# Expert loop with its loads reordered, the gate map stored in another layout, and the table casts spread differently

### What does this kernel compute?

```python
def peer_mixer(xn, w_query, sub_keys, u_tab, v_tab):
    q = (xt @ w_query).reshape(t, 8, 2, 64)
    s = jnp.einsum('thkd,hknd->thkn', q, sub_keys)       # scores against 2 x 128 sub keys
    vals, idx = lax.top_k(s, 16)
    cand = vals[:, :, 0, :, None] + vals[:, :, 1, None, :]
    best, pos = lax.top_k(cand.reshape(t, 8, 256), 16)   # 16 of 16384 experts per head
    expert = i1 * 128 + i2
    gate = jax.nn.softmax(best, axis=-1)
    ...
    a = jnp.einsum('cd,ced->ce', xb, u_tab[eb])
    w = gb * jax.nn.gelu(a, approximate=False)
    return jnp.einsum('ce,ced->cd', w, v_tab[eb])
```

### Which lines change?

Three things change. The map `wdr` has the axes block of tokens, second key, first key, token, so that a store writes 8 KB in a row for each partition, and VectorE reads its gates as four rows of 128. The loop's loads are issued in another order: each one stands at the step at which its buffer comes free. Eight casts leave the first stage (the norm): attention has 36 of them in place of 30, and the projection stage 12 in place of 10.

```diff
--- before.py
+++ after.py
@@ -70,7 +70,7 @@
     hs = nc.dram_tensor("hs", [T, D], F32, kind="Internal").ap()
     xts = nc.dram_tensor("xts", [NCH, 128, 8, 512], BF16, kind="Internal").ap()
     scs = nc.dram_tensor("scs", [T, 2048], F32, kind="Internal").ap()
-    wdr = nc.dram_tensor("wdr", [NCH, 128, 128, 512], BF16, kind="Internal").ap()
+    wdr = nc.dram_tensor("wdr", [NCH, 4, 128, 128, 128], BF16, kind="Internal").ap()
     w_in_v = w_in.rearrange("(k p) n -> p k n", p=128)
 
     with contextlib.ExitStack() as st:
@@ -302,7 +302,6 @@
                                 outer(e, "ca2_step", 2 * i, CA2[:, 4 * i:4 * i + 4], 4 * i, 1, 9, Q4, Cre, Q5, Cim, ALU.add, pt1, pt2)
                             e.wait_ge(sem("ca2_step"), 16)
                             phases(e, "phase1_step", 1)
-                            convert(e, 0, 8)
                             e.wait_ge(sem("w_u_in"), 128)
 
                         @block.tensor
@@ -568,7 +567,7 @@
                             e.wait_ge(sem("u_psum"), 16)
                             load_rows(e, w_gl, w_glu.rearrange("(k p) n -> p k n", p=128), 4, "w_gl_in")
                             e.wait_ge(sem("U_in3"), 128)
-                            convert(e, 8, 18)
+                            convert(e, 0, 10)
 
 
             wgrp2 = sbuf(s1, "wgrp2", [128, 2, 8, 512], BF16)
@@ -594,7 +593,7 @@
                         load_rows(e, w_sb, w_s5b.rearrange("(k p) n -> p k n", p=128), 4, "w_sb_in")
                         load_group(e, 0)
                         load_group(e, 1)
-                        convert(e, 18, 24)
+                        convert(e, 10, 16)
 
                     @block.tensor
                     def _(e):
@@ -738,7 +737,7 @@
                             e.wait_ge(sem("bm_in%d" % (a % 2)), 16 * (a // 2 + 1))
                             e.tensor_tensor(out=BMa[a % 2], in0=BMa[a % 2], in1=maskt[:], op=ALU.add).then_inc(sem("bm_done"), 1)
                             if a >= 1:
-                                convert(e, 24 + 10 * (a - 1), 24 + 10 * a)
+                                convert(e, 16 + 12 * (a - 1), 16 + 12 * a)
 
                     @block.tensor
                     def _(e):
@@ -894,7 +893,7 @@
                         load_rows(e, w_o, w_out.rearrange("(k p) n -> p k n", p=128), 8, "w_o_in")
                         load_rows(e, wq, w_pq.rearrange("(k p) n -> p k n", p=128), 8, "wq_in")
                         e.dma_start(out=sk.rearrange("p h n -> p (h n)"), in_=skbd).then_inc(sem("sk_in"), 16)
-                        convert(e, 54, 64)
+                        convert(e, 52, 64)
                         for m in range(32):
                             n, c = m // 4, m % 4
                             cs_ = slice(c * 512, (c + 1) * 512)
@@ -1062,7 +1061,7 @@
             xc = [sbuf(s2, "xc%d" % i, [128, 8, 512], BF16) for i in range(2)]
             ug = [sbuf(s2, "ug%d" % i, [128, 8, 256], BF16) for i in range(4)]
             vg = [sbuf(s2, "vg%d" % i, [128, 4, D], BF16) for i in range(4)]
-            wg = [sbuf(s2, "wg%d" % i, [128, 4, 512], BF16) for i in range(3)]
+            wg = [sbuf(s2, "wg%d" % i, [128, 4, 4, 128], BF16) for i in range(3)]
             gl = [sbuf(s2, "gl%d" % i, [128, 512], BF16) for i in range(3)]
             hh = [sbuf(s2, "hh%d" % i, [128, 8, 512], BF16) for i in range(2)]
             acc = sbuf(s2, "acc", [128, 4, D])
@@ -1130,7 +1129,8 @@
                 if S % 8 == 0 and S >= 16:
                     e.wait_ge(sem("pv_psum"), S - 8)
                 e.wait_ge(sem("gl_done"), S + 1)
-                e.tensor_tensor(out=hh[S // 8 % 2][:, S % 8, :], in0=gl[S % 3][:], in1=wg[q % 3][:, S % 4, :], op=ALU.mult).then_inc(sem("hm_done"), 1)
+                e.tensor_tensor(out=hh[S // 8 % 2][:, S % 8, :].rearrange("p (b t) -> p b t", b=4), in0=gl[S % 3][:].rearrange("p (b t) -> p b t", b=4),
+                                in1=wg[q % 3][:, :, S % 4, :], op=ALU.mult).then_inc(sem("hm_done"), 1)
 
             def v_dve(e, V):
                 tb, dh = V % 8 // 2, V % 2
@@ -1367,8 +1367,7 @@
                         e.wait_ge(sem("w_evac"), 32 * (b + 1))
                         for d in range(ND):
                             i1s = slice(d * 128 // ND, (d + 1) * 128 // ND)
-                            e.dma_start(out=wdr[b // 4, i1s, :, (b % 4) * 128:(b % 4 + 1) * 128].rearrange("a p t -> p a t"),
-                                        in_=stage[:, i1s, :]).then_inc(sem("w_st"), 16)
+                            e.dma_start(out=wdr[b // 4, b % 4, :, i1s, :], in_=stage[:, i1s, :]).then_inc(sem("w_st"), 16)
 
             def front_dve(e, S):
                 for b, p in front(S):
@@ -1380,25 +1379,34 @@
             with nc.Block() as block:
                 @block.sync
                 def _(e):
+
+
                     e.wait_ge(sem("uv_cast"), 16 * 64)
-                    for q in range(NSTEP // 4):
-                        c, qc = q // 32, q % 32
-                        if qc == 0:
-                            if c >= 2:
-                                e.wait_ge(sem("a_psum"), 128 * (c - 1))
-                            e.dma_start(out=xc[c % 2][:], in_=xts[c]).then_inc(sem("xc_in%d" % (c % 2)), 16)
-                        for G in (2 * q, 2 * q + 1):
+                    for T in range(-8, NSTEP):
+                        if T % 128 == 108 or T == -8:
+                            c = (T + 20) // 128
+                            if c < NCH:
+                                if c >= 2:
+                                    e.wait_ge(sem("a_psum"), 128 * (c - 1))
+                                e.dma_start(out=xc[c % 2][:], in_=xts[c]).then_inc(sem("xc_in%d" % (c % 2)), 16)
+                        if T % 2 == 0 and 0 <= (T + 6) // 2 < NSTEP // 2:
+                            G = (T + 6) // 2
                             if G >= 4:
                                 e.wait_ge(sem("a_psum"), 2 * (G - 3))
                             e.dma_start(out=ug[G % 4][:].rearrange("p k n -> p (k n)"), in_=udr[(G % 64) * 128:(G % 64 + 1) * 128, :]).then_inc(sem("ug_in%d" % (G % 4)), 16)
-                        if q >= 4:
-                            e.wait_ge(sem("pv_psum"), 8 * (q // 2 - 1))
-                        e.dma_start(out=vg[q % 4][:].rearrange("p a d -> p (a d)"), in_=vdr[qc * 128:(qc + 1) * 128, :]).then_inc(sem("vg_in%d" % (q % 4)), 16)
-                        if qc == 0:
-                            e.wait_ge(sem("w_st"), 16 * ND * 4 * (c + 1))
-                        if q >= 3:
-                            e.wait_ge(sem("hm_done"), 4 * (q - 2))
-                        e.dma_start(out=wg[q % 3][:], in_=wdr[c, 4 * qc:4 * qc + 4].rearrange("a p t -> p a t")).then_inc(sem("wg_in%d" % (q % 3)), 16)
+                        if T % 4 == 1 and (T + 7) // 4 < NSTEP // 4:
+                            q = (T + 7) // 4
+                            if q % 32 == 0:
+                                e.wait_ge(sem("w_st"), 16 * ND * 4 * (q // 32 + 1))
+                            if q >= 3:
+                                e.wait_ge(sem("hm_done"), 4 * (q - 2))
+                            e.dma_start(out=wg[q % 3][:], in_=wdr[q // 32, :, :, 4 * (q % 32):4 * (q % 32) + 4, :].rearrange("b p a t -> p b a t")).then_inc(sem("wg_in%d" % (q % 3)), 16)
+                        if T % 8 == 1 and T >= 1:
+                            g = (T - 1) // 8
+                            if g >= 2:
+                                e.wait_ge(sem("pv_psum"), 8 * (g - 1))
+                            for q in (2 * g, 2 * g + 1):
+                                e.dma_start(out=vg[q % 4][:].rearrange("p a d -> p (a d)"), in_=vdr[(q % 32) * 128:(q % 32 + 1) * 128, :]).then_inc(sem("vg_in%d" % (q % 4)), 16)
                     for tb in range(4):
                         e.wait_ge(sem("out_st%d" % tb), 16 * NCH)
```

### What did one profiled run look like?

How to read it: one execution, slowest core, us unless ns; L and a number is a source line. 1 busy time by engine, 2 the same in 40 slices (tenths; PEclk the granted TensorE clock), 3 DMA queues, 4 the chain that set the end, 5 groups by cost and what they waited for, 6 DMA issues and landing times.

```text
span 4128.1 us, 47032 instructions; the slowest of 8 cores (4100.6 to 4128.1 us)
## 1 busy us (share of the span) xinstructions
PE 2807.5 (68%) x13972; PEld 1310.8 (32%) x14224; DVE 2146.7 (52%) x5992; ACT 1071.5 (26%) x1773; POOL 283.3 (7%) x376
## 2 busy tenths in 40 slices
PE   1142965555598412277797787897787897788988
PEld 0111432222243111133343343343343343334433
DVE  7824234544322199975665665675565664222222
ACT  1110244444224222331231232232231232111111
POOL 7500120100220000000000000000000000000000
PEclk9765986677798655588998898899898998899999
DMA  3559978870695403256446455446556445554443
GB/s 79 77 92 120 121 95 95 105 82 1 100 141 194 168 26 87 74 182 195 152 164 203 155 204 188 159 166 202 166 191 204 154 153 183 178 185 187 153 179 138
DMA packets 453063, 587.92 MB, mean 142 GB/s; under 512 B 295120, under 2 KB 378192, under 8 KB 429776
## 3 DMA queue, kind: packets, MB, share of 16 engines
q1 hardware_dynamic: 150224, 398.66, 26.8%
q0 software_dynamic: 39424, 119.12, 19.7%
q10 hardware_dynamic: 263168, 67.11, 6.7%
HBM read 561.34 MB, written 176.16 MB: 179 GB/s over the span
## 4 chain that ended last, share of the span: by engine, by line
PE 36%; DMA 10%; ACTq 9%; DVE 6%; issue 3%; ACT 1%; SPq 0%; DVEq 0%; POOL 0%; POOLq 0%
PE P L1116 19%; PE P L1104 16%; ACTq L1370 9%; DMA wg<-wdr 8%; PE P L1317 2%; DVE acc L1143 1%; DMA wdr<-stage 1%; DMA acc<-hs 1%; DVE o L1301 0%; DVE o L1303 0%; DMA s_sb<-scs 0%; DVE o L1306 0%; ACT stage L1327 0%; DVE idxu L1164 0%; SPq L1396 0%
## 5 line engine op out<-in xcount | busy, mean ns | idle before, releaser
L1116 PE MATMUL P<-vg,hh 128*128 128x512 bf16 x3982 | 1028.3, 401 | 383.4 <-DVE acc L1143 375.0
L1104 PE MATMUL P<-xc,ug 128*128 128x512 bf16 x4017 | 993.2, 388 | 4.2 <-issue 0.2
L1124 ACT ACTIVATE gl<-P 128x512 bf16<-128x512 f32 x512 | 303.1, 597 | 1773.6 <-PE P L1104 1355.0
L1133 DVE TENSOR_TENSOR hh<-gl,wg 128x512 bf16<-128x512 bf16 x512 | 213.5, 417 | 916.0 <-DMA wg<-wdr 526.0
L1116 PEld LDWEIGHTS P<-vg,hh 128*128 128x128 bf16 x4096 | 398.4, 101 | 840.5 <-issue 476.4
L1104 PEld LDWEIGHTS P<-xc,ug 128*128 128x128 bf16 x4096 | 411.4, 101 | 519.1 <-issue 68.0
L1143 DVE TENSOR_TENSOR acc<-P,acc 128x512 f32<-128x512 f32 x512 | 351.4, 686 | 184.7 <-PE P L1116 157.4
L1317 PE MATMUL P<-o 128*128 128x128 bf16 x2048 | 210.3, 241 | 210.4 <-DVE o L1306 135.2
L1327 ACT CAST stage<-P 128x512 bf16<-128x512 f32 x512 | 288.2, 584 | 187.2 <-PE P L1317 102.0
L1317 PEld LDWEIGHTS P<-o 128*128 128x128 bf16 x2048 | 160.8, 106 | 311.5 <-issue 227.7
L1306 DVE TENSOR_TENSOR o<-o,itg 128x4096 bf16<-128x4096 bf16 x64 | 145.9, 2279 | 0.0
(11 more groups left out here) (253 smaller groups left out, 3030.0 us busy)
## 6 DMA issues: line engine op xcount, KB each, us to landing
ug<-udr SPq DMA_DIRECT2D x256, 512.0 KB, 7.5
vg<-vdr SPq DMA_DIRECT2D x128, 1024.0 KB, 9.2
wdr<-stage ACTq DMA_DIRECT2D x64, 1024.0 KB, 18.3
wg<-wdr SPq DMA_DIRECT2D x128, 512.0 KB, 10.3
udr<-peer_u POOLq DMA_DIRECT2D x32, 1024.0 KB, 51.8
vdr<-peer_v POOLq DMA_DIRECT2D x32, 1024.0 KB, 61.0
scs<-w_ga SPq DMA_DIRECT2D x16, 1024.0 KB, 5.0
s_sb<-scs POOLq DMA_DIRECT2D x16, 1024.0 KB, 6.2
```

The costliest lines, as they stand in the source:

```text
L1104: t = e.matmul(P[S % 3][:], lhsT=ug[G % 4][:, k, (S % 2) * 128:(S % 2 + 1) * 128], rhs=xc[c % 2][:, k, :], start=k == 0, stop=k == 7)
L1116: t = e.matmul(P[3 + V % 2][:], lhsT=hh[g % 2][:, i, tb * 128:(tb + 1) * 128], rhs=vg[(2 * g + i // 4) % 4][:, i % 4, dh * 512:(dh + 1) * ...
L1124: e.activation(out=gl[S % 3][:], in_=P[S % 3][:], func=AF.Gelu).then_inc(sem("gl_done"), 1)
L1133: e.tensor_tensor(out=hh[S // 8 % 2][:, S % 8, :], in0=gl[S % 3][:], in1=wg[q % 3][:, S % 4, :], op=ALU.mult).then_inc(sem("hm_done"), 1)
```

### How long did it take before?

| quantity | value |
|---|---|
| median of three runs | 4135.62 us |
| profiled execution, its span on the slowest core | 4129.61 us, 4128.1 us |
| TensorE busy, mean granted clock | 2807.5 us (68%), 0.835 |
| VectorE, ScalarE busy | 2146.7 us (52%), 1071.5 us (26%) |
| first load of `wg`, last store of `wdr` issued | 1768.6 us, 3576.5 us |
| stores of `wdr` (64 of 1 MB): time of one issue, then to landing | 4.834 us and 18.3 us in the median, at most 19.655 us and 27.6 us |
| median time to landing of `ug`, `vg`, `wg` | 7.5, 9.2, 10.3 us |
| VectorE waiting for `wg` | 526.0 us in 61 waits |
| VectorE busy from 2300 to 2600 us | 186.99 us of 300 |
| packets of the store queue | 263168 for 67.11 MB |

### Did it help?

Faster: a run takes 11.0% less time than it did.

The changed kernel takes 3685 us (median of three executions, 3677.75 to 3685.76 us) against 4135.6 us. The ratio is 0.8905, with a 95% interval of 0.8879 to 0.8931. All times here are of executions in which no die of four cores ran at a lowered clock. The profiled execution took 3685.05 us, its span is 3683.2 us.

What follows compares the result with a forecast made beforehand. The prediction took TensorE to bound the expert loop. From 4136 us it subtracted 373 us for the loop, 30 us for the casts and 10 us for the ramp, about 3720 us, with a range of 3640 to 3850 us.

Steps and rivals of the forecast that it cites:

- The loop is bounded by TensorE: Expert loop: without the stops only TensorE's steps are left, together 1851 us against 2359 us in the kernel before.
- The short issue: Expert loop, gate map stores: 128 pieces of 8 KB make each issue about as short as a weight load's, against about 26 us for four.
- The two gains: Expert loop: ending ScalarE's holds by store issues (8.9% of the chain) and VectorE's waits for gate tile loads (7.7%).
- Kept back too much: Expert loop: 135 us of the 508 us held back for remaining losses, so the loop gives about 373 us.
- three reasons: Expert loop, for the 135 us: ScalarE's wait for landing stores, accumulator reloads at three chunk ends, VectorE behind in heavy steps.
- the wait of ScalarE until the stores have landed: Expert loop: about 5 us a block of tokens before ScalarE fills the stage again, part of the 135 us.
- The three ends of a chunk: Expert loop: the accumulator's reload at three chunk ends, part of the 135 us, with no size of its own.
- The casts: Before the second stage: without queued casts about 30 us go; casts moved later meet idle transfer time in attention, costing nothing much.
- The ramp: The stretch before the expert loop, set by VectorE: it gives 10 us.
- The clock: Expert loop, strongest way to slower: a granted clock of 0.75 makes 1851 us 2468 us, kernel about 4210 us; slower 0.02.
- the 508 us: Expert loop: the difference between 2359 us now and the 1851 us of TensorE's steps, before 135 us is kept back.
- The sum: Whole kernel: 4136 - 373 - 30 - 10, about 3720 us, range 3640 to 3850 us; faster by over 2% 0.96.

### Why was the prediction nearly right, and where it was not?

**The main cause.** The kernel became faster because TensorE no longer stops in the expert loop. From its first expert product to the end TensorE was idle for 394 of 2357 us before, and for 48 of 1921 us after. Its busy time for the same products fell as well, from 1963 to 1873 us: after a stop of 10.10 us eight products took 3.57 us at a granted clock of 0.50, where they take about 1.9 us at 1.00, and the mean granted clock of the loop rose from 0.92 to 0.99. So about 346 us of the loop's gain are stops, and about 90 us the slow products behind them. Two kinds of stop were taken away, and they were measured one at a time. With the new order of loads alone the kernel took 3843.0 us in place of 4139.9 us, with the new layout of the gate map alone 4084.2 us, with the new casts alone 4128.5 us, with all three 3685 us. The larger cause is the order: the gate tile stood in SyncE's in-order queue behind a load that waits for an expert group to end, and was asked for only when VectorE needed it. Moving this one load ahead of the second weights, with the new layout in place, took the time from 4084.2 to 3773.3 us (on another chip, where the kernel before was 5.5 us slower).

**The loop is bounded by TensorE.** Right. The forecast counted 1851 us for the loop's products at the spacing of undisturbed steps (3.67 us). The loop took 1921 us, from the first expert product at 1762.3 us to 3683.2 us; before it took 2357 us.

**The short issue.** Right, and the mechanism is shown. Four stores of 1 MB in 256-byte pieces held ScalarE for 27 us, in 8 KB pieces for 3.5 us, and no gelu runs meanwhile. The kernel with small pieces and the new order, where most holds are 21 to 22.4 us, took 3843.0 us; the changed kernel with ScalarE kept busy by copies until 20.8 to 21.5 us behind the first store of each group, at the small number of packets, took 3842.8 and 3849.7 us. The Trainium skill says in "DMA: Bandwidth & Descriptors" (Specifications) that 512 B is the least transfer for line rate; the pieces here have 256 B before and 8 KB after. The trace agrees in the sign: the store queue's 67.11 MB took 6.7% of 4128.1 us before and 4.8% of 3683.2 us after, 4.1 us a MB against 2.6 us. But that is not where this kernel lost its time.

**The two gains are not a sum.** The forecast took both stops away at once and priced neither by itself. Before each was run alone, 180 us were expected of the order and 235 us of the layout, and both sizes were missed: measured were 297 us and 56 us, and with the casts' 11 us they leave 91 us of the 455 us that come only with all together. From one group of stores to the next the loop took 153.9 us before, 134.5 us with the order alone, 148.7 us with the layout alone, and 121.6 us with both (each the mean of eleven). With the layout alone the four stores are issued within 3.1 us, and a gate tile asked for in that moment lands after 15.6 us in place of 7. In the changed kernel a gate tile asked for 11 to 19 us behind the first store lands after 13 to 14 us too, but it is needed only about seven steps later, and VectorE's list of waits has none for it.

**Kept back too much.** The forecast kept 135 us back from the loop; it needed about 70 (1921 - 1851). This term of the sum was mis-sized. Of its three reasons, the wait of ScalarE until the stores have landed was forecast at about 5 us a block of tokens, 60 us for twelve. It was real, 38.3 us in nine waits in the loop, but TensorE has its tiles nine steps ahead, and waited only 17.6 us for the stage. VectorE did not fall behind although it is busy 99 of 123 us. The three ends of a chunk are what is left, with TensorE idle 6.0, 5.9 and 8.8 us in the stretches around them.

**The casts.** This step failed: about 30 us were forecast for taking eight casts out of the first stage, and "cost nothing much" for where they went. The second stage did start 32.1 us earlier (at 204.95 us in place of 237.03 us), and of that 26.7 us were left at the start of attention and 23.6 us at its end, so attention, which took six of the casts, lost 3 us by them at most. But the loop's block began only 6.5 us earlier. Two of the eight casts had gone to the projection, where its loads of residual rows share the transfer engines with them: VectorE waited 18.4 us for one such tile, and the stage took 352.2 us in place of 335.1 us. With these two casts moved into attention the stage took 336.1 us, the wait was gone, and the one execution measured took 3649.9 us, 19 us less in the mean of the eight cores. The Trainium skill says in "DMA: Bandwidth & Descriptors" (Rules for kernel authors) that spreading transfers over several issuing engines gives no bandwidth, since all run on the same 16 DMA engines. The trace agrees: the casts were GpSimd's and the late rows SyncE's, while the transfer share stood at 0.96 to 1.06 over the first 150 us of the projection. It was 0.88 to 1.05 there in the kernel before, so it is the run with the two casts moved that shows the cause.

**The ramp.** Of the 10 us forecast for the stretch from the start of the loop's block to the first product 2 came. The first load of a gate tile, which waits for the last stores ahead of the loop, was issued 20 us earlier (1749.0 against 1768.6 us), but the first product followed them by 13.4 us in place of 2.2 us: in the new order the first gate tile's load comes ahead of those of the first weights, and waits for the stores.

**The clock.** The strongest way to slower, a lower clock in a loop without pauses, did not occur: the stretches of the loop show 0.93 to 1.00, and 1.00 in most. (The 4210 us that were put on it for the kernel leave out the 135 us that the forecast kept back.) The clock moved the other way. The forecast did not name it as part of the gain; it stood inside the 508 us between the loop's length and 1851 us, and brought the 90 us told above.

**The sum.** The forecast of 3720 us is 35 us from the measured time partly by luck, as its misses cancel: the loop gave 436 us in place of 373, the casts 6.5 us in place of 30, the ramp 2 us in place of 10.

### What carries over to other kernels?

In an in-order queue a load inherits the waits of all loads ahead of it: write down for each the step at which its buffer comes free and the step at which it is needed, and sort by the first. Count the time for which an issuing engine is held by a transfer of many small pieces as work of that engine; if it also feeds TensorE, lay out the memory so that the pieces get long. Count with a stop of TensorE also the slower products behind it: here they were 90 us beside 346 us of idle time. Two stops that overlap have no prices of their own, so test both alone and together before dropping one, and look for what moved transfers will collide with in the stage that receives them.

### What was not expected of the hardware?

The time for which ScalarE is held by the same store is not fixed, and seems to depend on what else moves: four issues in 256-byte pieces took 27 to 30 us in the loop of the kernel before, 14.2 to 14.3 us at each of the four blocks ahead of its loop, and mostly 21 to 22.4 us, at three of the twelve blocks 14.3 us, with the new order; in 8 KB pieces they took 3.1 to 4.4 us in either order. And the chain of waits can name a transfer for 199 us that costs almost nothing: it follows what released each step last, and TensorE was busy for 121.26 of 123 us across such a piece.
